# A hybrid decoder layer on eight cores: work of the front stage in another order, and the final scaling of each block moved from VectorE to GpSimd in two passes

### What does this kernel compute?

```python
ada = silu(c) @ w_ada + b_ada            # six rows of shift, scale, gate
h = modulate(rmsnorm(x, g_mix), shift_a, scale_a)
gq, gk, gv, gr, gg, mq, mk, mv = split(h @ w_in)     # 512 wide parts, gg is 16 wide
log_a = log_sigmoid(gg @ w_gla_gate + b_gla_gate) / 16
o_gla = rmsnorm(gla_mixer(gq, gk, gv, log_a), g_gla_out) * silu(gr)  # chunked scan
o_moba = moba_mixer(mq, mk, mv, rel_bias)  # top 3 key blocks of 256, softmax
x = x + gate_a * (concat(o_gla, o_moba) @ w_out)
h = modulate(rmsnorm(x, g_mlp), shift_m, scale_m)
x = x + gate_m * (square(relu(h @ w_ff1)) @ w_ff2)   # 1024 -> 4096 -> 1024
return rmsnorm(x, g_final)
```

### Which lines change?

The items of the front stand in another order. gg comes first and gz behind the second group of K, gz2 behind km; kn, sqq and gz3 move into the output projection where there is one, and qn and the gate steps gt come one group later among those of V. The K evictions go from VectorE to ScalarE. In the first two iterations the GLA steps are set 9 ticks apart and not 7, and the casts of weights wait for other events. In the last iterations the buffers of the last two blocks change places, and their loads and stores are issued elsewhere. `fin` leaves VectorE: GpSimd makes it as four multiplications by the reciprocal norm and then four by g_final. The diff is cut to its core.

```diff
-GLA_AT = {}
+GLA_WIDE = ((3, 0), (5, 0), (4, 3), (9, 4), (6, 4), (8, 7), (7, 11))
+GLA_AT = gla_ticks(GLA_STEPS, 7)
+GLA_ALONE = gla_ticks(GLA_WIDE, 9)
@@ front
+            self.group("gg", n, 0, None)
             for i in range(4):
                 self.group("K", n, i, s)
                 if f > 0:
                     add(("fin", f - 1, i))
+                if i == 1:
+                    self.gz(n)
...
             add(("km", n, T))
+            add(("gz2", n))
             add(("sqk", n, T))
...
-            self.take(("kn", n), "A")
-            add(("kn", n))
-            add(("sqq", n))
+            if not prev:
+                self.kn(n)
+                add(("sqq", n))
+                add(("gz3", n))
...
-            if n == self.nb:
-                for i in range(4):
-                    self.otr(n - 1, i)
-            for i in range(4):
-                add(("fin", f - 1, i))
-            if prev:
-                self.early(n, ("out", 0))
-            for tt in range(NT):
-                add(("so", f - 1, tt))
...
-        if here:
-            self.group("gg", n, 0, None)
         if prev:
             for ch in range(2):
                 s = self.slot(n, ("out", ch))
...
                     if here and ch == 0 and tt == 1:
-                        self.gz(n)
+                        self.kn(n)
+                    if here and ch == 0 and tt > 1:
+                        add(("sqq" if tt == 2 else "gz3", n))
...
-                if masks and i != 1:
-                    self.gt(n, T, max(0, i - 1))
+                if masks:
+                    self.gt(n, T, i)
@@ ticks
-        if late:
-            for tt in range(NT):
-                self.load("xr", f + 1, tt)
+        steps = GLA_AT if prev else GLA_ALONE
         for t in range(64):
+            if late and t == 6:
+                for tt in range(NT):
+                    self.load("xr", f + 1, tt)
+            if not here and t == 1:
+                for tt in range(NT if f == self.nb - 1 else 0):
+                    add(("fin", f - 1, tt))
+                for tt in range(NT):
+                    add(("so", f - 1, tt))
@@ buffers, casts and final scaling
     def xsum(m):
-        return x1 if m < nb - 1 else R
+        return R if m == nb - 2 else x1
+
+    def xres(m):
+        return x1 if m == nb - 1 else R
...
-                if i in (1, 3, 5):
-                    ready(e, ({1: "K", 3: "V", 5: "qk"}[i], 1, 3))
+                if i < 4:
+                    ready(e, ("bo", i))
+                elif i < 7:
+                    ready(e, (("K", "V", "qk")[i - 4], 1, 3))
...
+            for g in range(nb + LAG + 1):
+                m = g - LAG - 1
+                if m >= 0:
+                    e.wait_ge(bcast_in, 48)
+                    e.wait_ge(rs_s[2], 2 * m + 2)
+                    for tt in range(NT):
+                        e.tensor_scalar(out=xsum(m)[:, tt, :], in0=xsum(m)[:, tt, :], scalar1=rstd[2][:, tt:tt + 1], scalar2=None,
+                                        op0=ALU.mult).then_inc(fin_half, 1)
+                    for tt in range(NT):
+                        e.wait_ge(fin_half, 4 * m + tt + 1)
+                        e.tensor_tensor(out=xsum(m)[:, tt, :], in0=xsum(m)[:, tt, :], in1=gfin_bc[:], op=ALU.mult).then_inc(fin_done, 1)
@@ engines
+                elif kind == "K":                                    # ScalarE
+                    e.activation(out=Kt[:, pr, T * TB:(T + 1) * TB], in_=ps[k][:, :], func=AF.Copy).then_inc(free[k], 1)
-                elif kind == "K":                                    # VectorE
-                    e.tensor_copy(out=Kt[:, pr, T * TB:(T + 1) * TB], in_=ps[k][:, :]).then_inc(free[k], 1)
-                elif kind == "fin":                                  # VectorE
-                    e.wait_ge(rs_s[2], 2 * g + 2)
-                    e.scalar_tensor_tensor(out=xsum(g)[:, tt, :], in0=xsum(g)[:, tt, :], scalar=rstd[2][:, tt:tt + 1], in1=gfin_bc[:],
-                                           op0=ALU.mult, op1=ALU.mult).then_inc(fin_done, 1)
```

More of the change, by code:

```diff
@@ L31, with gla_ticks @@
 GLA_STEPS = ((3, 0), (5, 0), (4, 2), (9, 2), (6, 2), (8, 3), (7, 5))
-GLA_AT = {}
-for _c in range(4):
-    for _k, _t in GLA_STEPS:
-        GLA_AT.setdefault(7 * _c + _t + 2, []).append((_c, _k))
+GLA_WIDE = ((3, 0), (5, 0), (4, 3), (9, 4), (6, 4), (8, 7), (7, 11))
+def gla_ticks(steps, pace):
+    at = {}
+    for c in range(4):
+        for k, t in steps:
+            at.setdefault(pace * c + t + 2, []).append((c, k))
+    return at
+GLA_AT = gla_ticks(GLA_STEPS, 7)
+GLA_ALONE = gla_ticks(GLA_WIDE, 9)
 def _t5_bucket(rel):
@@ L255, in front @@
                 self.ada(7)
-        else:
-            if n == self.nb:
-                for i in range(4):
-                    self.otr(n - 1, i)
-            for i in range(4):
-                add(("fin", f - 1, i))
-            if prev:
-                self.early(n, ("out", 0))
-            for tt in range(NT):
-                add(("so", f - 1, tt))
         if prev and f % self.nblk == 0:
@@ L279, in front @@
                     if here and ch == 0 and tt == 1:
-                        self.gz(n)
+                        self.kn(n)
+                    if here and ch == 0 and tt > 1:
+                        add(("sqq" if tt == 2 else "gz3", n))
             add(("rs", f, 1))
-        elif here:
-            self.gz(n)
         if here:
-            self.take(("qn", n), "A")
-            add(("qn", n))
             s = self.vslot if n == 0 else self.slot(n, ("in", 2576, 512))
@@ L292, in front @@
                 if i == 0:
+                    self.take(("qn", n), "A")
+                    add(("qn", n))
+                if i == 1:
                     add(("bnd", n))
                     add(("bnd8", n))
-                    add(("gz2", n))
-                if masks and i != 1:
-                    self.gt(n, T, max(0, i - 1))
+                if masks:
+                    self.gt(n, T, i)
                 if prev and i == 1:
@@ L300, in front @@
                         add(("xs", f, 1, tt))
-                if i == 3:
-                    add(("gz3", n))
             if n == 0:
@@ L309, in front @@
         elif prev:
+            for i in range(4):
+                self.otr(n - 1, i)
             for tt in range(NT):
                 add(("xs", f, 1, tt))
+            for tt in range(NT):
+                add(("fin", f - 1, tt))
             self.tp(f, 1, 0, None)
@@ L319, in front @@
                 self.group("gr", n, i, sr)
-                if masks and i == 0:
-                    self.gt(n, T, 3)
                 self.group("gv", n, i, sv)
@@ L343, in front, with kn @@
                 self.ada(5)
+    def kn(self, n):
+        self.take(("kn", n), "A")
+        self.items.append(("kn", n))
     def gz(self, n):
@@ L369, in ticks @@
                 self.early(n + 1, ("out", 0) if n + 1 >= LAG else ("in", 2576, 512))
-            if (n, t) in ((0, 25), (1, 25)):
+            if n < 2 and t == 52:
                 j = 7 + 4 * n
@@ L373, in ticks @@
                 self.ada(j - 1, 5)
-            if n == 1 and t == 40:
+            if n == 1 and t == 58:
                 self.ada(11, 5)
@@ L385, in ticks @@
             if here:
-                for cc, k in GLA_AT.get(t, ()):
+                for cc, k in steps.get(t, ()):
                     self.gla(n, k, 4 * n + cc)
@@ L417, in ticks @@
                         add(("st", f, 2, tt))
-            if late and t in (4, 12):
-                self.early(n, ("out", t // 8))
+            if late and t in (4, 16):
+                self.early(n, ("out", t // 16))
             if late and (8 <= t < 12 or 20 <= t < 24):
@@ L712, in build_nc @@
         fin_done = sem("final_scaled")
+        fin_half = sem("final_times_rstd")
         seq0 = sem("state_cleared")
@@ L833, in _ @@
                         e.wait_ge(xs_done[0], 4 * (m + LAG) + tt + 1)
-                    elif m < nb - 1 and tt == 0:
+                    elif m == nb - 1:
+                        e.wait_ge(x_out[tt], 16 * (nb - 2))
+                    elif tt == 0:
                         gla_read(e, nb - 1)
-                    elif tt == 0:
-                        e.wait_ge(x1_done, 8 * m)
-                    e.dma_start(out=R[:, tt, :], in_=x_d.ap()[b, T * TB + tt * 128:T * TB + (tt + 1) * 128, :]).then_inc(x_in[tt], 16)
+                    e.dma_start(out=xres(m)[:, tt, :], in_=x_d.ap()[b, T * TB + tt * 128:T * TB + (tt + 1) * 128, :]).then_inc(x_in[tt], 16)
                 elif it[0] == "w":
@@ L909, in _ @@
                 r0, c0 = 1024 * (i % 4), 512 * (i // 4)
[L910 to L913, removed]
+                if i < 4:
+                    ready(e, ("bo", 4 + i))
+                elif i < 6:
+                    ready(e, (("K", "V")[i - 4], 2, 3))
                 e.dma_start(out=wb_2.ap()[r0:r0 + 1024, c0:c0 + 512], in_=w_ff2_d.ap()[r0:r0 + 1024, c0:c0 + 512]).then_inc(cast_2[i], 16)
-            for g in range(nb):
```

(28 more changed lines are left out.)

### What did one profiled run look like?

The page is one execution under the profiler, slowest core; times in us unless marked ns, Lnnn a source line. Parts: engine busy times, 40 slices in busy tenths (PEclk is TensorE's granted clock), DMA queues, the critical chain, the costliest instruction groups (busy, mean ns, idle before and its releaser), DMA issues.

```text
span 3775.1 us, 70509 instructions; the slowest of 8 cores (3754.5 to 3775.1 us)
## 1 busy us (share of the span) xinstructions
PE 3442.6 (91%) x21814; PEld 1696.8 (45%) x21814; DVE 1729.0 (46%) x3946; ACT 1996.9 (53%) x3950; POOL 155.5 (4%) x290
## 2 busy tenths in 40 slices
PE   5766799999999999899999999999999999997888
PEld 2333344444445444444445444444445445443333
DVE  1333444636363544635454553635455453634322
ACT  1456465565455575665456465665546465563211
POOL 1000010000000000010000000010000000010000
PEclk7778799999999999999999999999999999998999
DMA  9979945435454545434554545445454544434444
GB/s 225 220 136 172 151 142 183 129 124 167 157 174 151 163 135 175 146 120 154 168 168 157 168 132 165 143 135 160 148 180 133 188 138 153 147 107 149 131 145 134
DMA packets 484817, 582.30 MB, mean 154 GB/s; under 512 B 16527, under 2 KB 449103, under 8 KB 484468
## 3 DMA queue, kind: packets, MB, share of 16 engines
q1 hardware_dynamic: 434132, 517.05, 43.9%
q0 software_dynamic: 37856, 48.16, 8.3%
q10 hardware_dynamic: 12480, 12.58, 1.2%
HBM read 553.54 MB, written 61.87 MB: 163 GB/s over the span
## 4 chain that ended last, share of the span: by engine, by line
PE 77%; ACT 7%; DMA 5%; issue 5%; DVE 5%; ACTq 1%; SPq 0%; DVEq 0%
PE ps L1060 23%; PE ps L1016 21%; PE ps L1025 7%; PE ps L1002 6%; PE ps L1170 6%; PE ps L1046 4%; PE ps L1182 4%; DMA s_arena<-w_ada 2%; PE ps L990 2%; ACT s_Pt L1385 1%; ACT s_on L1364 1%; DMA s_wslot<-wb 1%; DMA s_wslot<-wb_out 1%; ACTq L1220 1%; DMA s_x<-w_ada 1%
## 5 line engine op out<-in xcount | busy, mean ns | idle before, releaser
L1385 ACT ACTIVATE s_Pt<-ps,s_nbias 128x512 bf16<-128x512 f32 (+3 forms) x1280 | 729.4, 621 | 548.4 <-PE ps L1170 462.0
L1016 PE MATMUL ps<-s_hT,s_wslot 128*128 128x512 bf16 x4096 | 981.0, 382 | 41.9 <-DMA s_wslot<-wb 33.5
L1060 PE MATMUL ps<-s_wslot,s_arena 128*128 128x512 bf16 x4096 | 935.3, 379 | 0.0
L1016 PEld LDWEIGHTS ps<-s_hT,s_wslot 128*128 128x128 bf16 x4096 | 372.1, 98 | 437.9 <-issue 72.7
L1060 PEld LDWEIGHTS ps<-s_wslot,s_arena 128*128 128x128 bf16 x4096 | 379.9, 98 | 409.5
L1669 DVE TENSOR_TENSOR s_arena<-s_arena 128x512 bf16<-128x512 bf16 x512 | 217.5, 425 | 596.7 <-ACT s_arena L1395 587.8
L1395 ACT ACTIVATE s_arena<-ps 128x512 bf16<-128x512 f32 x448 | 267.0, 596 | 328.4 <-PE ps L1016 326.5
L1025 PE MATMUL ps<-s_wslot,s_hT 128*128 128x512 bf16 x1536 | 373.0, 396 | 51.6 <-DVE s_gmx L1530 27.8
L1002 PE MATMUL ps<-s_hT,s_wslot 128*128 128x512 bf16 x1536 | 346.1, 386 | 11.4 <-ACT s_hT L1268 5.6
L1182 PEld LDWEIGHTS ps<-s_Vn,s_Pt 128*128 128x128 bf16 x4352 | 219.9, 99 | 133.8 <-issue 33.9
L1170 PE MATMUL ps<-s_Qa,s_hT 128*128 128x512 bf16 (+3 forms) x896 | 252.6, 357 | 29.7 <-ACT s_Pt L1385 29.3
(11 more groups left out here) (181 smaller groups left out, 3215.6 us busy)
## 6 DMA issues: line engine op xcount, KB each, us to landing
s_wslot<-wb SPq DMA_DIRECT2D x256, 1024.0 KB, 5.5
s_wslot<-wb_in SPq DMA_DIRECT2D x93, 1024.0 KB, 7.0
s_R<-x SPq DMA_DIRECT2D x128, 512.0 KB, 6.7
s_wslot<-wb_out SPq DMA_DIRECT2D x32, 1024.0 KB, 7.3
out<-s_x SPq DMA_DIRECT2D x60, 512.0 KB, 3.2
wb<-w_ff POOLq DMA_DIRECT2D x16, 1024.0 KB, 49.5
s_hT<-s_Kt POOLq DMA_DIRECT2D x224, 64.0 KB, 3.2
s_arena<-w_ada SPq DMA_DIRECT2D x4, 2048.0 KB, 29.1
```

The costliest lines, as they stand in the source:

```text
L1016: mm = e.matmul(ps[k][:, :], lhsT=wv(sl)[:, kc, c0:c0 + 128], rhs=hT[1][:, kc, :], start=(kc == 0), stop=(kc == 7), skip_group_check=True)
L1060: mm = e.matmul(ps[k][:, :], lhsT=uT[:, fc, tt * 128:(tt + 1) * 128], rhs=wv(sl)[:, fl, :], start=(fc == 0), stop=(fc == 31), skip_group_c ...
L1385: e.activation(out=Pt[:, (2 * st + par) % NPT, lo:TB], in_=ps[k][:, lo:TB], func=AF.Exp, bias=nbias[:, h:h + 1], scale=1.0).then_inc(free[ ...
```

### How fast was the old version?

| | us |
|---|---|
| median of 3 runs | 3782.73 (3781.57 to 3784.22) |
| profiled execution, its own time | 3776.62 |
| span of its slowest core | 3775.1 |
| PE busy | 3442.6 (91%) |
| ACT busy | 1996.9 (53%) |
| DVE busy | 1729.0 (46%) |
| POOL busy | 155.5 (4%) |

### What was expected?

TensorE, busy 91% of the span, was taken to set the time, its idle time being what can be won: 3783 - 93 (four waits) + 36 (late weights) + 10 (tail) = 3736 us, range 3690 to 3785.

### Did it help?

Run time went up by 2.3%.

| | before | after |
|---|---|---|
| median, us | 3783.5 | 3869.5 |
| ratio, after to before | | 1.0226 (95%: 1.0203 to 1.0249) |
| span of the slowest core, us | 3775.1 | 3864.5 |
| PE busy, us (share) | 3442.6 (91%) | 3437.1 (89%) |
| POOL busy, us (share) | 155.5 (4%) | 521.8 (14%) |

The changed kernel is slower by 86 us. In some executions the cores of one die run at a lower clock and take some per cent longer; all ratios leave those out, and so do single times that are given in place of a median.

A forecast was written before the change was run, and what follows sets the result against it.

The forecast's parts named there:

- Four waits of TensorE: Idle time of TensorE for ggT, gmx, MLP weights and GLA steps, which the reorder was to cut by 93 us together.
- late weights: Second out-projection weights, loaded behind the stores on SyncE's queue: 3 us charged in each of 12 steady fronts, 36 us.
- the tail: End of the kernel: two scalings on the chain become four multiplications, the other four wait behind them, about 10 us more.
- ggT: TensorE's 41.3 us wait for ggT, to go almost whole with gg and gz ahead.
- gmx: TensorE's 27.8 us wait for gmx: 20 us to go with gate steps one V group later and scans moved away.
- the GLA output: TensorE's 22.4 us wait, of which the wider spacing of the GLA steps should save 12 us.
- MLP weights near the end: TensorE's 33.5 us wait behind loads of x that wait for a buffer; block 15 in the other buffer saves 20.
- the length of the passes: GpSimd's scaling: 1.2 us for a first pass, 2.5 us for a second, about 15 us a block; VectorE needed about 6.
- the margin: In the front shown, scaling begins at 2355.8 and the first four output groups end near 2374.5; weights land at 2378.
- the strongest way to a slower kernel: A GpSimd pass twice as long as estimated: 15 us more per steady front, 180 us, near 3900 us; slower had 0.14.
- all milder forms: Milder forms of longer GpSimd passes, with VectorE and GpSimd slowing each other, would leave the time unchanged.
- the second one who waits: VectorE may wait for stored rows of x, which the PSUM banks mostly absorb; no time charged.

### Why was the prediction wrong?

**What it said.** Four waits of TensorE would shrink by 93 us through the reorder; GpSimd's two passes would give 36 us back through late weights and 10 us in the tail; 3736 us, faster. Measured: 3869.5 us, slower by 2.26% (2.03 to 2.49).

**The main cause.** The scaled rows of each block are finished too late. GpSimd takes 23.2 us for a block where VectorE takes 4.9 us (6.7 us in the kernel before, between its evictions of K), and the load of the second half of the output weights stands behind the four stores of those rows on SyncE's queue. TensorE waits 155.2 us for these weights in 13 fronts; with the scaling put back to VectorE and all else kept, that wait is 0.5 us and the kernel takes 3664.4 us, 205 us less (196 us by the ratios to the kernel before). With only the first of the two passes, 11.9 us a block, it takes 3680.9 us. The reorder alone had gained about 110 us, the scaling on top of it costs about 196, and the sum is the measured +86 us.

**The reorder: a gain as forecast, but not made up as forecast.** Predicted 93 us. The kernel with the reorder alone is at 0.9708 (0.9669 to 0.9747) of the kernel before, 96 to 125 us less. In it TensorE's waits for ggT, the input of the gate path (41.3 us), and for gmx, the scores from which key blocks are chosen (27.8 us, of which 20 were counted), are gone, and the one for the GLA output fell from 22.4 to 8.0 us. Its wait for MLP weights near the end fell from 33.5 to 18.3 us, 15 of the 20 us forecast. That makes 99 us. But a new wait of 18.3 us for MLP weights stands in its first 640 us, where the casts of these weights were moved, so over the span that wait is 37.0 us and not less. What made up for it stands in no term: the wait for output weights fell from 13.2 to 0.5 us, and the granted clock of the slowest core rose from 0.955 to 0.962. All of TensorE's waits together fell by 68 us (316 to 248); the other part of the gain was not traced. That the sum of 93 us came near is thus in part luck. In the changed kernel the wait for MLP weights near the end is 27.8 us, 26.9 of them at once, behind stores that wait for GpSimd.

**The step that failed: the length of the passes.** The prediction estimated 1.2 us for a first pass and 2.5 us for a second, 15 us a block. The first was the term that was mis-sized: a first pass takes 2.84 us at its shortest and in the median, more than twice the estimate, although it reads one tile and a column and not two tiles. Over four tiles that alone is 6.6 us a block. The second pass was estimated well: its shortest took 2.34 us for 128x1024. In one steady front of the changed kernel both took longer, 2.98 and 2.82 us (11.93 and 11.28 us for four), which is another 1.8 us over the estimate; so a block took 23.2 us and not 15. With the scaling alone moved, in the old order, the means are 2.84 and 2.42 us, 21.0 us a block: 2.2 us of the 23.2 come with the new order of the front, and the rest of the error is there without it. The Trainium skill, GPSIMD Engine Reference, Elementwise side-by-side cycle accounting, gives 4497 ns for a two-input add of 2048 float32 elements; half of that, 2.25 us, is an estimate that the trace nearly agrees with (2.34 us). The Trainium skill, GPSIMD Engine Reference, Engine selection, calls one-input work on GpSimd "roughly line-rate"; here a multiplication by a column took 2.84 us where VectorE's fused one took 1.28 us, and the measurement decides.

**From there the sum was steep.** The prediction had the mechanism and the queue right: stores behind the scaling, the load behind the stores, TensorE behind the load, with an end at about 15 us and so 3 us of wait (3.5 by its own figures) in each of 12 fronts. It also had the margin right: from the start of the scaling to the end of the first four output groups it reckoned 18.7 us, and the changed kernel shows 18.95. The 8.2 to 8.4 us more go into the wait one for one, so 3 becomes about 12 us in 13 fronts, 155 us for 36. In one such front it is 13.1 us, since the load was waited for 8.4 us after its issue and not 7. The margin was used up at about 12 us a block, as the kernel with the first pass alone shows (10.3 us of wait in all), and past it there was nothing to absorb an error. The prediction named this as the strongest way to a slower kernel, with a pass twice as long and 3900 us, but gave it and all milder forms a chance of 0.14. With no row of GpSimd arithmetic in the trace that was too small.

**The tail.** Predicted 10 us more; measured 29.5 us from the last matmul to the end against 11.9, so 17.6 us more, as the last block goes through the same passes.

**Put at nothing: the second one who waits.** The prediction said that VectorE may wait for stored rows and that the PSUM banks mostly absorb this, and charged nothing. While TensorE is held by the weights this looks true, 29.8 us of VectorE's time in the changed kernel. With the stores issued by GpSimd the weights were in time and the kernel was still at 1.015 (1.0058 to 1.0242) of before: VectorE then waited 146.8 us to write into the buffer that was still being scaled, and TensorE about 86 us for VectorE's evictions behind it. Moving the stores to another queue is thus no cure, and doing the block tile by tile on GpSimd was none either (1.0076, 1.0053 to 1.0098).

**Contention.** Two-input work on VectorE does get slower beside GpSimd: in the changed kernel the float32 subtractions over 128x1024 take 2096 ns in the mean and not 1222, the adds of the output projection over 128x512 964 and not 692, and the scans 1567 and not 1212. The Trainium skill, GPSIMD Engine Reference, Specifications, says that the SBUF interfaces are shared with VectorE instructions "with two SBUF inputs"; the trace agrees for the subtractions. It is not the main cause: GpSimd arithmetic of larger size beside the reorder, with nobody waiting, cost about 32 us, and the kernel with the first pass alone, whose scans are slowed as much (1567 ns), is within 17 us of the one with VectorE scaling. The slower subtractions, 28 us of VectorE time in 32 of them (65.7 against 37.8), are in neither run. But they are not needed for the loss: in the kernel before with nothing but the scaling moved to GpSimd, subtractions and scans kept 1222 and 1208 ns (only the adds were slowed, to 957 ns), and it lost 4.15%, with a wait of 116.4 us for output weights. And little of them can reach TensorE: all its waits for VectorE come to 80.4 us in the changed kernel and to 67.9 us with the scaling on VectorE, 12.5 us apart, and those for ScalarE to 74.4 and 78.4 us. How these 12.5 us divide among slower work and late rows is open. Contention may cost more the other way round: GpSimd's passes take 2.2 us a block longer in the new order than in the old one. As late rows are paid one for one, that is an estimate of some 29 us in 13 fronts, a part of the 155 us. That the slowed subtractions are what lengthens them is likely but not shown.

### What carries over to other kernels?

Work moved off a busy engine to an idle one is priced by when its result is due, not by the share of time that the idle engine has left: list everyone who waits for the result, in whichever queue, and the slack of each. Where one engine issues stores and loads in the order of a list, as SyncE does here, a store that waits holds back loads that have nothing to do with it. When one waiter is set free and little comes back, look for the next that hangs on the same late event; here only an earlier result helped.

### What did the runs show of the hardware?

- On GpSimd the one-input multiplication by a column (2.84 us for 128x1024 float32) was slower than the multiplication of two tiles (2.34 us). In pieces of 128x204, each waiting for the one before, one took 1104 ns and the other 686 ns in the mean, and 788 and 525 ns at the shortest; that is above a fifth of the long ones, so pieces are dear.
- A wait of 13 us costs more than itself. Four stretches of one steady front of the changed kernel, around such a wait (window in us, its length, then busy time of PE, PEld, DVE, ACT and POOL, granted clock, DMA share, GB/s):

```profile
2404.00:2421.00 17.00, 17.00 (x82) 7.47 (x80) 11.69 (x8) 12.46 (x16) 17.00 (x7) 1.00 0.08 32
2421.00:2434.00 13.00, 0.23 (x2) 0.00 (x0) 6.08 (x8) 4.67 (x6) 4.46 (x2) 0.60 0.71 231
2434.00:2438.00 4.00, 3.63 (x11) 1.41 (x12) 0.21 (x1) 0.00 (x0) 0.00 (x0) 0.61 1.09 355
2438.00:2443.00 5.00, 5.00 (x25) 2.25 (x23) 3.97 (x7) 2.31 (x5) 0.00 (x0) 1.00 0.20 65
```

While TensorE is idle the granted clock falls from 1.00 to 0.60, the mean of a stretch, so mostly the lower of its two levels (1.2 GHz and not 2.4), and it is still 0.61 in the first 4 us of matmuls after the wait. All output matmuls together took 252.7 us of PE against 226.8 us for 1003 of 1024 with VectorE scaling, some 21 us more when each missing record is put in at the mean of the others. With the weights' 155 us and the longer tail's 17.6 us that is 194 us, against 196 to 205 measured; it is no exact account, as other waits shift by up to 14 us in both directions.
